# Layer 1's projections in another order: a tile's queries in two neighbouring blocks, its gates in the next two

## What was changed

The projections of a tile are dealt to four neighbouring blocks in another order: four queries, four queries, four gates, four gates. The key goes where it went, ahead of the first of these blocks, the value ahead of the third. The first tile has all eight of its gates ahead of the first scores, where it had four. The order of steps inside a block with gates or queries is as it was, except that it now goes by the block's place in the tile and not by odd and even. No arithmetic changes.

```diff
--- before.py
+++ after.py
@@ -179,38 +179,36 @@
 
 
     order = [("k", -1, 0), ("v", -1, 0)] + [("q", 0, j) for j in range(6)] + [("k", 0, 0)]
-    order += [("q", 0, j) for j in range(6, 8)] + [("v", 0, 0)] + [("z", 0, c) for c in range(4)]
+    order += [("q", 0, j) for j in range(6, 8)] + [("v", 0, 0)] + [("z", 0, c) for c in range(8)]
 
     def fills(n):
 
-        t = n // 4 + 1
-        if n % 2:
-            t, c = ((n + 1) // 4, 0) if n % 4 == 3 else (n // 4, 4)
-            steps = [("z", t, c + k) for k in range(4)]
-        else:
-            steps = [("v", t, 0)] if n % 4 else [("k", t, 0)]
-            steps += [("q", t, 2 * (n % 4) + j) for j in range(4)]
-        return steps if t < NT1 else []
+        t, part = n // 4 + 1, n % 4
+        if t >= NT1:
+            return []
+        if part < 2:
+            return [("k", t, 0)] * (part == 0) + [("q", t, 4 * part + j) for j in range(4)]
+        return [("v", t, 0)] * (part == 2) + [("z", t, 4 * (part - 2) + j) for j in range(4)]
 
     for n in range(NB1 + 1):
         b, c, d = n - 1, n - 2, n - 3
-        fill = fills(n)
-        if n % 2:
+        fill = fills(n)[-4:]
+        if n % 4 >= 2:
 
             period = [("sv", n, 0), ("pt", b, 0), ("op", d, 1), ("sv", n, 1), ("fill", 0, 0), ("pt", b, 1), ("fill", 0, 0),
                       ("fa", c, 0), ("fill", 0, 0), ("fill", 0, 0), ("sv", n, 2), ("op", c, 0), ("sv", n, 3)]
-            period += fills(n + 1)[:1]
         else:
             period = [("sv", n, 0), ("pt", b, 0), ("op", d, 1), ("sv", n, 1), ("fill", 0, 0), ("fill", 0, 0), ("fa", c, 0),
                       ("sv", n, 2), ("pt", b, 1), ("fill", 0, 0), ("sv", n, 3), ("op", c, 0), ("fill", 0, 0)]
-            if n == 0:
-                period.insert(0, ("fill", 0, 0))
-            else:
-                fill = fill[1:]
-            if n == NB1:
-                period = [("sv", n, 0), ("pt", b, 0), ("op", d, 1), ("sv", n, 1), ("fa", c, 0), ("sv", n, 2), ("pt", b, 1),
-                          ("sv", n, 3), ("sv", n + 1, 0), ("op", c, 0), ("sv", n + 1, 1), ("op", c, 1), ("fa", b, 0),
-                          ("op", b, 0), ("op", b, 1)]
+        if n == 0:
+            period.insert(0, ("k", 1, 0))
+        if n == NB1:
+            period = [("sv", n, 0), ("pt", b, 0), ("op", d, 1), ("sv", n, 1), ("fa", c, 0), ("sv", n, 2), ("pt", b, 1),
+                      ("sv", n, 3), ("sv", n + 1, 0), ("op", c, 0), ("sv", n + 1, 1), ("op", c, 1), ("fa", b, 0),
+                      ("op", b, 0), ("op", b, 1)]
+        if n % 2:
+
+            period += [step for step in fills(n + 1)[:1] if step[0] in "kv"]
         for what, m, j in period:
             if what == "fill":
                 order += [fill.pop(0)] if fill else []
@@ -289,7 +287,7 @@
             when = now + (lag if i >= 0 else 11.5 if name == "kd" else min(lag, 6.0))
             if name == "kd" and i == 0:
                 when = now + 10.0
-            if name == "zs" and (i, j // 4) != (0, 0):
+            if name == "zs" and i > 0:
 
                 when = max(when, table)
             orders[eng].append((when, no, (name, i, j)))
```

## The program it belongs to

```python
def odd_mixer(y, cos, sin, w_in, b_in, sinks, w_out, b_out):
    proj = y @ w_in + b_in
    q, k, v, z = jnp.split(proj, [1024, 1152, 1280], axis=-1)
    q = partial_rotary(q.reshape(b, s, 16, 64), cos, sin)
    k = partial_rotary(k.reshape(b, s, 2, 64), cos, sin)
    attn = sliding_window_gqa_sinks(q, k, v.reshape(b, s, 2, 64), sinks)
    return (attn * jax.nn.silu(z)) @ w_out + b_out
...
scores = jnp.where(band, q @ k.T * 64 ** -0.5, -inf)   # 128 queries against 256 keys
m = jnp.maximum(jnp.max(scores, -1), sink)
p = jnp.exp(scores - m)
out = (p / (p.sum(-1) + jnp.exp(sink - m))) @ v
```

## Where the time went without the edit

| what | before |
|---|---|
| median of 3 runs | 1533.61 us (1533.10 to 1534.24) |
| the profiled execution | 1533.16 us |
| its span, slowest core (core 2) | 1531.4 us |
| spans of the 8 cores | 1510.6 to 1531.4 us |
| TensorE matmul busy, share of the span | 1434.8 us, 94% |
| VectorE busy | 858.7 us, 56% |
| ScalarE busy | 703.1 us, 46% |
| GpSimd busy | 499.1 us, 33% |
| granted clock of TensorE, mean of core 2 | 0.978 |

### One profiled run, no edit

The page is one execution under the profiler, slowest core; times in us unless marked ns, Lnnn a source line. Parts: engine busy times, 40 slices in busy tenths (PEclk is TensorE's granted clock), DMA queues, the critical chain, the costliest instruction groups (busy, mean ns, idle before and its releaser), DMA issues.

```text
span 1531.4 us, 29743 instructions; the slowest of 8 cores (1510.6 to 1531.4 us)
## 1 busy us (share of the span) xinstructions
PE 1434.8 (94%) x8400; PEld 719.1 (47%) x8400; DVE 858.7 (56%) x1605; ACT 703.1 (46%) x1398; POOL 499.1 (33%) x879
## 2 busy tenths in 40 slices
PE   3999999999999999999999999879888999999984
PEld 2444444444444444645556444434444555554442
DVE  3445554554654653645545446335656777776775
ACT  4244343342442442433434332246665677677762
POOL 2321231231231331322323232132535445445334
PEclk9999999999999999999999999889998999999997
DMA  8995332431431331533332283267897667675542
GB/s 164 173 187 94 105 68 49 127 60 49 131 56 49 118 56 47 132 58 110 53 100 63 57 154 77 111 192 139 169 183 167 170 176 177 179 176 150 145 111 83
DMA packets 161575, 178.62 MB, mean 117 GB/s; under 512 B 115480, under 2 KB 125432, under 8 KB 157704
## 3 DMA queue, kind: packets, MB, share of 16 engines
q1 hardware_dynamic: 152776, 134.90, 34.0%
q0 software_dynamic: 8208, 41.42, 17.2%
q10 hardware_dynamic: 432, 0.41, 0.1%
HBM read 122.27 MB, written 67.78 MB: 124 GB/s over the span
## 4 chain that ended last, share of the span: by engine, by line
PE 79%; DVE 6%; issue 5%; ACT 4%; DMA 3%; POOL 2%; SPq 1%; DVEq 0%; ACTq 0%; POOLq 0%
PE ps L646 40%; PE ps L726 14%; PE ps L742 12%; PE ps L823 5%; PE ps L790 3%; PE ps L653 1%; ACT P L830 1%; ACT L830 1%; DMA XP<-Kc 1%; PE ps L807 1%; PE ps L809 1%; DVE SW L1068 1%; DMA PF<-P 1%; DVE ps L1166 1%; DVE SZ L973 1%
## 5 line engine op out<-in xcount | busy, mean ns | idle before, releaser
L646 PE MATMUL ps<-yT,we 128*128 128x512 bf16 (+1 forms) x3456 | 692.0, 362 | 0.0
L646 PEld LDWEIGHTS ps<-yT,we 128*128 128x128 bf16 x3456 | 337.6, 98 | 344.5 <-issue 4.3
L742 PE MATMUL ps<-yL,w 128*128 128x512 bf16 (+1 forms) x1096 | 254.3, 384 | 1.9 <-DVE y1s L970 1.5
L726 PE MATMUL ps<-wo,big 128*128 128x512 bf16 x1056 | 230.4, 379 | 5.0 <-DVE big L970 3.5
L830 ACT ACTIVATE P<-ps,nm 128x128 bf16<-128x128 f32 x512 | 144.8, 371 | 74.8 <-DVE nm L973 74.4
L970 DVE TENSOR_TENSOR h<-ps,h 128x512 f32<-128x512 f32 x130 | 89.3, 687 | 149.2 <-PE ps L726 136.5
L726 PEld LDWEIGHTS ps<-wo,big 128*128 128x128 bf16 x1056 | 102.9, 98 | 128.4 <-issue 7.6
L1311 POOL TENSOR_TENSOR big<-SW,SZ 128x512 bf16<-128x512 f32 (+1 forms) x72 | 94.8, 1317 | 208.5 <-DVE SW L970 208.5
L742 PEld LDWEIGHTS ps<-yL,w 128*128 128x128 bf16 x1096 | 104.8, 99 | 120.9 <-issue 11.6
L1068 DVE TENSOR_TENSOR_SCAN SW<-SU,wcar 128x512 f32<-128x512 f32 (+1 forms) x72 | 86.4, 1200 | 115.2 <-POOL SU L1294 94.4
L973 DVE SCALAR_TENSOR_TENSOR SZ<-SU,cstt,SZ 128x512 f32<-128x512 f32 (+1 forms) x144 | 101.8, 707 | 77.9 <-ACT SZ L830 66.1
(11 more groups left out here) (108 smaller groups left out, 1469.8 us busy)
## 6 DMA issues: line engine op xcount, KB each, us to landing
h<-x_ext SPq DMA_DIRECT2D x33, 512.0 KB, 5.1
h1d<-h SPq DMA_DIRECT2D x32, 512.0 KB, 2.9
h1d<-rowc POOLq DMA_DIRECT2D x32, 512.0 KB, 8.1
h<-h1d SPq DMA_DIRECT2D x32, 512.0 KB, 4.5
out<-h SPq DMA_DIRECT2D x32, 512.0 KB, 3.3
y1d<-y1s SPq DMA_DIRECT2D x33, 256.0 KB, 2.2
yL<-y1d SPq DMA_DIRECT2D x33, 256.0 KB, 5.0
we<-wB POOLq DMA_DIRECT2D x8, 1024.0 KB, 16.5
```

The lines of the kernel that those rows point to most:

```text
L646: r = e.matmul(out=ps[:, b, 0:n], lhsT=wk[:, kc, :], rhs=src(kc), start=kc == 0, stop=kc == 7)
L726: r = e.matmul(out=ps[:, bk, :], lhsT=big[:, kc, 128 * st:128 * st + 128], rhs=wo[:, kc, 512 * nh:512 * nh + 512], start=o == 0, stop=o == 15)
L742: r = e.matmul(out=ps[:, b, 0:n], lhsT=wk[:, kc, :], rhs=src(kc), start=kc == 0, stop=kc == 7)
```

## A guess before measuring

The prediction took TensorE to bound layer 1 and summed its waits: +1.5 (start) - 3.5 (end) - 5 (middle) = -7 us. This gave 1526.5 us, between 1517 and 1535 us.

## On the chip

New time over old: 1.0168, so slower.

The changed kernel is slower: ratio to the kernel before 1.0168, 95% interval 1.0138 to 1.0199, some 26 us. The changed kernel took 1557.25 to 1563.49 us; the profiled execution took 1557.25 us.

A forecast was written before the change was run, and what follows sets the result against it.

The forecast's parts named there:

- the third, on the middle of layer 1: Middle of layer 1: 11.3 us of waits for a later tile's queries and gate evictions should go; counted as -5 us.
- The rival of the prediction: Two gate blocks in a row: exponentials fall behind, some 2 us in each of seven tiles, about 1540 us; slower: 0.12.
- The start: Around layer 1's first scores: four more gates move scores back 2.6 us, later projections run at full clock; +1.5 us.
- The end: Near layer 1's end: block 29 loses its last four gates, 16.20 to 12.70 us; -3.5 us.

## Review

### Why the prediction was wrong

The prediction said 1526.5 us (1517 to 1535 us), faster at a chance of 0.72; the kernel became slower, ratio 1.0168 (1.0138 to 1.0199), about 26 us.

The main cause: a key or value projection used to stand behind every gate block up to block 25, and the change left the first of a tile's two gate blocks without one (bare). After a gate block ScalarE has to return from the gates' function table to that of the exponentials, and from the block's third scores to the next block's first scores a chain of 5.3 us runs (scores, maximum on VectorE, table load of 1.28 us, four exponentials of 1.14 us). TensorE had 5.0 us of work to put into it before, and 3.2 us after: the wait went from 0.31 to 2.04 us. On core 2 block 14, bare, also has two small waits of 0.35 and 0.42 us, which come with the value projection's new place ahead of the gates; it took 16.81 us where a block of the same work, four projections and no wait, took 13.51 us. The three waits make 2.81 us, and each holds TensorE 0.17 us longer than recorded (eight matmuls are recorded as 1.89 us, and without a wait the next starts after 1.72 us): 3.3 us together, the whole difference.

In the 16 blocks from 12 to 27, the quietest stretch, 234.5 us became 246.4 us in the mean of the cores, 3.0 us for each tile; seven tiles have a bare block, and the same rate gives an estimate of 21 us of the mean core's 24 us. Runs show the cause from three sides: with the value projection put back behind a gate block the stretch took 235.6 us and the whole fell to 1.0055 of the kernel before; with the old order spoiled in this one point, one gate block of two bare, it took 258.9 us and the whole 1.0196, more than the bare end alone accounts for, as the value's bank also came free late (a wait of 1.02 us) and the matmuls behind the wait often ran slowly; and with a useless projection of 1.73 us put behind the bare block of the changed kernel the stretch took 245.3 us, no more than without it, with the wait down to 0.32 us.

The step that failed was the third, on the middle of layer 1, put at -5 us; blocks 4 to 27 grew by 15.1 us in the mean of the cores. The prediction counted the value projection's new place as a gain alone, as it no longer follows gate evictions (waits of 3.72 and 3.16 us), and counted 5 us for that and for a later tile's queries (4.43 us). Those waits did go. But what the projection had done in its old place was not in the sum: it filled the chain behind the gate block. That could be read before: on core 2 TensorE waited 0.26 to 0.61 us behind the gate blocks of the quiet stretch, but 2.08 us behind block 27, a gate block without a projection after it:

```profile
1448.65 0.79 PE L790 MATMUL ps<-Kbd,qT 128*128 128x512 bf16 x2 [2.08 <-ACT P L830]
```

In blocks 4 to 11, where transfers are crowded, the waits that went were replaced by others (on core 2 6.44 us for exponentials, ahead of which ScalarE itself waited 5.98 us for GpSimd, and 5.89 us for a gate bank), and the stage grew from 135.4 to 138.6 us.

The rival of the prediction, that the two gate blocks in a row would let the exponentials fall behind by some 2 us in each of seven tiles (1540 us), had the place and the size of the wait nearly right and its reason wrong. In the quiet stretch of the changed kernel ScalarE was busy 69% of the time and idle for 1.65 us just ahead of the table load. With gate blocks still neighbours, but each with a projection behind it, the stretch took 235.6 us; with gates and queries in turn, 234.5 us.

The start, forecast at +1.5 us, was mis-sized too. On core 2 the stretch from the last transposes of layer 0 to the first scores grew from 36.7 to 38.8 us (forecast +2.6 us), and the 16 matmuls behind them took 3.62 us instead of 5.70 us, as forecast; then waits of 1.62 and 2.61 us for exponentials gave part of it back. But core 2 had the longest wait for the first queries, 4.26 us; on the other cores TensorE idled 0.35 to 3.52 us there, so four more gates had less idle time to fill, and in the mean of the cores that stretch grew by 4.7 us. Blocks 0 to 3 grew by 6.1 us where a gain was forecast: the first bare gate block lies there, with 2.4 us behind it on every core, and on five cores TensorE newly waits 2.46 to 4.13 us for GpSimd; their shares weren't separated. With the first tile's gates ahead and queries and gates in turn the whole kernel took 1.0018 (1.0004 to 1.0033) of the time before, so the gates ahead of the first scores are not the cause of the loss.

The end, forecast at -3.5 us. Block 29 went from 16.20 to 12.72 us on core 2, as forecast, and from 16.13 to 11.88 us in the mean of the cores, but its neighbours gave most of that back: block 28 grew by 0.9 us, block 30 by 0.4 us and all behind it by 1.6 us, so that -1.4 us is left from block 28 on. Why they grew wasn't isolated.

What stays open: with the value projection behind a gate block 0.55% remained (0.32 to 0.78%), against 0.18% with queries and gates in turn. Their quiet stretches differ by 1.1 us only, and so do their profiled executions as a whole (1528.4 and 1527.4 us in the mean of the cores; of the first that was the fastest run of ten, 1534.62 us with a median of 1542.32 us). So the traces don't show where the rest lies. Nor is it known how much of the loss in blocks 0 to 11, 9.3 us, is the bare blocks' own and how much other waits that the new order brought.

Neighbouring gate blocks look like a grouping of ScalarE's work by function table, but the trace shows none: the scores' exponentials lie between their gates, and blocks 14 and 15 have two table loads each, at 1253.99, 1260.44, 1270.89 and 1277.84 us on core 2, as each gate block had before. The number of ScalarE's instructions fell only from 1398 to 1396. The Trainium skill, page "ScalarE: Activation LUTs", section "Rules for kernel authors", advises to group functions by table set and to do all of one set before switching; this change doesn't do that.

### What to carry to other kernels

Before a filler is moved, ask which chain it covers in its old place: measure the chain from the last step that starts it to the first that waits for it, and count TensorE's work between. Here the covered chain showed as a wait of 0.3 us, and a place in the same kernel where the cover was missing, behind block 27, showed the 2.08 us that a bare end leaves. A useless piece of work put into a suspected gap (here 1.73 us into each of seven), and a time that doesn't rise, is a cheap sign that the gap is a chain's and not the engine's.

### What the runs showed of the hardware

The table load that leads back to the exponentials began only when the exponentials' input was there: on core 2 after the change ScalarE idled 1.65 us, until VectorE had the maximum at 1260.31 us, and then took 1.28 us for the load from 1260.44 us on, which so lay on the chain in full. Ahead of the gates the last exponential ended at 1253.98 us, the load ran from 1253.99 us, and the first gate began at 1255.29 us. The Trainium skill, page "ScalarE: Activation LUTs", section "What ACT_TABLE_LOAD costs", states about 1283 ns for the load, which the trace bears out, and a drain of about 1380 ns beside it, which this trace doesn't show.

The same wait can cost more than its length, but mostly did not: behind the 2.04 us that end at 1263.13 us on core 2 after the change the granted clock was in the mean 0.67 of full speed (2.4 GHz) for the next 3.58 us, and 8 matmuls took 3.12 us; behind those that end at 1326.16 and 1387.50 us the same 8 took 1.89 us. Of the 32 blocks behind a bare one in blocks 12 to 27 (8 cores, 4 tiles) six took 17.4 us and the others 15.7 to 15.9 us.
